# Attention scores with keys on partitions: softmax by pairs of heads

## The edit

Scores stand with 128 keys on partitions and the queries of two heads along the row: four tiles of 128 x 132 for a pair. K is now the stationary operand of the score products and the queries move. A key's norm is a number of its partition, multiplied in by one VectorE operation a pair; the 16 spread products, their split and their copies are gone. Queries are multiplied by their norm in natural layout before they are turned. The peak of a query is taken in two stages: the largest over four tiles by VectorE, two turns on TensorE, the largest over the row; it is then spread over the partitions by two products and subtracted. The exponent works on the whole pair, without a sum; the sums over keys are taken by VectorE over the tiles and by TensorE over the partitions, a step later. The probabilities need no turn. The key sums stand behind the score products, no longer between them. The mix of the last four heads goes in two parts of two heads. One more buffer of raw weights (ROOT_RAW) waits for the turned queries and no longer for the last scores. Some buffers move in the memory map.

```diff
+MIX_PARTS = [1] * (GROUPS - 1) + [2]
+MIX_UNIT = {}
+for _g in range(GROUPS):
+    for _part in range(MIX_PARTS[_g]):
+        MIX_UNIT.update({(_g, _part, n): len(MIX_UNIT) + n for n in range(LT)})
...
-QUERY_TURNS_AFTER = {PAIRS // 2: 0, PAIRS - 1: 1}
+QUERY_TURNS_AFTER = {PAIRS - 2: 0, PAIRS - 1: 1}
...
                 if first == ROOT_RAW:
-                    sp.wait_ge(r_spread, HEADS)
-                    sp.wait_ge(scaled, HEADS)
+                    wait_turn(sp, TURN_Q[GROUPS - 1, 1])
...
             def turn_queries(half, part):
                 pe.wait_ge(dense_taken, DENSE["q"] + (half + 1) * PAIRS // 2)
-                if part:
-                    pe.wait_ge(q_roped, half + 1)
+                pe.wait_ge(q_roped if part else q_scaled, half + 1)
...
+            def score(p):
+                pair = slice(2 * p, 2 * p + 2)
+                if p:
+                    pe.wait_ge(scaled, p)
+                if 2 * p % GROUP == 0:
+                    wait_turn(pe, TURN_Q[2 * p // GROUP, 1])
+                    pe.wait_ge(q_masked, 2 * p // GROUP + 1)
+                def tile(t, i=None):
+                    at = t % 2 * 2 * P
+                    return banks[:, S_BANK + t // 2, at:at + PAIR] if i is None else \
+                        banks[:, S_BANK + t // 2, at + i * TOK:at + (i + 1) * TOK]
                 for t in range(TT):
...
+                    tok = slice(t * P, (t + 1) * P)
+                    pe.matmul(tile(t), kr_hi[:, tok], q_both[:, pair, :], start=t % 2 == 0, stop=False)
+                    pe.matmul(tile(t), kr_lo[:, tok], q_mask[:, 2 * p % GROUP:2 * p % GROUP + 2, :], start=False, stop=False)
+                    if t == 0:
+                        pe.matmul(tile(t)[0:TOK], edge_r[:, TOK:], edge_r[:, 0:TOK].unsqueeze(1).to_broadcast([P, 2, TOK]),
+                                  start=False, stop=False)
+                for i in range(2):
+                    h = 2 * p + i
+                    pe.wait_ge(k_split, h + 1)
+                    for t in range(TT):
+                        tok = slice(t * P, (t + 1) * P)
+                        mm = three(tile(t, i), (kT_hi[:, h % K_RING, tok], kT_lo[:, h % K_RING, tok]),
+                                   (qn_hi[:, h, :], qn_lo[:, h, :]), False, i == 1 and t % 2 == 1)
+                    mm.then_inc(scores_done, 1)
+            def turn_peaks(p):
+                n = TURN_PEAKS[p]
+                pe.wait_ge(peaks_ready, p + 1)
                 open_turn(n)
-                for t in range(TT):
-                    mm = pe.transpose(banks[:, turn_bank(n), t * TOK:(t + 1) * TOK],
-                                      scores[0:TOK, h % 2, t * P:(t + 1) * P], ident[0:TOK, 0:TOK])
+                for i in range(2):
+                    mm = pe.transpose(banks[0:TOK, turn_bank(n), i * P:(i + 1) * P], tile_peak[:, i * TOK:(i + 1) * TOK],
+                                      ident[:])
+                if p:
+                    mm = sum_rows(p - 1, turn_bank(n))
                 mm.then_inc(turned, 1)
...
+            def sum_rows(p, bank):
+                pe.wait_ge(tiles_summed, p + 1)
+                for i in range(2):
+                    mm = pe.matmul(banks[0:TOK, bank, SUM_COL + i:SUM_COL + i + 1], tile_sum[:, i * TOK:(i + 1) * TOK],
+                                   ones[:, 0:1], start=True, stop=True)
+                return mm
+            def spread_shift(p):
+                bank = turn_bank(TURN_PEAKS[p])
+                pe.wait_ge(peak_rounded, p + 1)
+                for i in range(2):
+                    at = SHIFT_COL + i * TOK
+                    mm = pe.matmul(banks[:, bank, at:at + TOK], peak[0:TOK, 2 * p + i:2 * p + i + 1].to_broadcast([TOK, P]),
+                                   ident_r[0:TOK, 0:TOK], start=True, stop=True)
+                mm.then_inc(shift_spread, 1)
...
+            def mix(g, part):
+                if part == 0:
+                    pe.wait_ge(c_split, TT)
+                    if g:
+                        pe.wait_ge(values_taken, g)
+                pe.wait_ge(probs_split, 2 * g + (part + 1 if g == GROUPS - 1 else 2))
+                to = mix_columns(g, part)
                 for n in range(LT):
-                    if n >= 2:
-                        pe.wait_ge(mix_split, g * LT + n - 1)
+                    m = MIX_UNIT[g, part, n]
+                    if n >= 2 or part:
+                        pe.wait_ge(mix_split, m - 1)
                     for t in range(TT):
                         still = slice(n * P, (n + 1) * P)
-                        mm = three(banks[:, n % 2, 0:GROUP * TOK], (c_hi[:, t, still], c_lo[:, t, still]),
-                                   (pT_hi[:, t, :], pT_lo[:, t, :]), t == 0, t == TT - 1)
+                        mm = three(banks[:, n % 2, to], (c_hi[:, t, still], c_lo[:, t, still]),
+                                   (pT_hi[:, t, to], pT_lo[:, t, to]), t == 0, t == TT - 1)
                     mm.then_inc(mix_done, 1)
...
             pe.wait_ge(consts_r, 2)
             for p in range(STEPS):
+                before = p - PEAK_LAG
+                if p > PEAK_LAG:
+                    turn_peaks(before)
                 if p < PAIRS:
                     keys(2 * p)
+                if p == PEAK_LAG:
+                    turn_peaks(before)
+                if p == STEPS - 1:
+                    embed(0, range(2))
+                if p > PEAK_LAG:
+                    spread_shift(before)
+                if p < PAIRS:
+                    keys(2 * p + 1)
+                if p == PEAK_LAG:
+                    spread_shift(before)
                 if p == 0:
                     turn_queries(1, 0)
...
                 if p in Y_AT:
                     turn_y(Y_AT[p], TURN_Y[Y_AT[p]])
                 if 0 <= p - SCORE_LAG < PAIRS:
...
+                    score(p - SCORE_LAG)
+                if p < PAIRS:
                     for m in range(2 * TT):
                         key_sum(p, m)
+                if p == 0:
+                    turn_queries(1, 1)
                 if p in VALUE_AT:
-                    pe.wait_ge(r_copied, min(HEADS, 2 * p))
                     values(VALUE_AT[p])
                 if p in MIX_AT:
-                    mix(MIX_AT[p], min(HEADS, 2 * p))
+                    for part in range(MIX_PARTS[MIX_AT[p]]):
+                        mix(MIX_AT[p], part)
                 if p == STEPS - 1:
                     embed(0, range(2, CHUNKS))
+            open_turn(TURN_ROWS)
+            sum_rows(PAIRS - 1, turn_bank(TURN_ROWS)).then_inc(turned, 1)
...
+            def exponent(p):
+                g = 2 * p // GROUP
+                wait_turn(act, TURN_PEAKS[p])
+                act.activation(scores[:], scores[:], ACT.Exp).then_inc(exp_done, 1)
+                act.wait_ge(exp_done, p + 1)
+                if g and 2 * p % GROUP == 0:
+                    act.wait_ge(mix_done, MIX_UNIT[g - 1, 0, LT - 1] + 1)
+                act.activation(pT_hi[:, :, pair_columns(p)], scores[:], ACT.Copy).then_inc(probs_hi, 1)
...
+            def query_norms(half):
+                hs = slice(half * HEADS // 2, (half + 1) * HEADS // 2)
+                dve.wait_ge(dense_taken, DENSE["q"] + (half + 1) * PAIRS // 2)
+                dve.tensor_scalar(var_q[own, hs], ss_q[own, hs], QKH * EPS, None, ALU.add).then_inc(var_ready, 1)
             def rotate_queries(half):
                 n = HEADS // 2
                 hs = slice(half * n, (half + 1) * n)
-                dve.wait_ge(dense_taken, DENSE["q"] + (half + 1) * PAIRS // 2)
+                dve.wait_ge(root_ready, Q_ROOT + half + 1)
+                dve.tensor_tensor(q_raw[own, hs, :], q_raw[own, hs, :],
+                                  scale_q[own, hs].unsqueeze(2).to_broadcast([TOK, n, QKH]), ALU.mult).then_inc(q_scaled, 1)
+                dve.wait_ge(q_scaled, half + 1)
...
+            def rest_of_probs(p):
+                to = pair_columns(p)
+                dve.wait_ge(probs_hi, p + 1)
+                dve.tensor_tensor(pT_lo[:, :, to], scores[:], f32(pT_hi[:, :, to]), ALU.subtract).then_inc(probs_split, 1)
+                dve.tensor_reduce(tile_sum[:], scores[:].rearrange("p t n -> p n t"), AX.X, ALU.add).then_inc(
+                    tiles_summed, 1)
...
+            def scale_scores(p):
+                dve.wait_ge(root_ready, K_ROOT + p + 1)
+                dve.wait_ge(scores_done, 2 * p + 2)
+                if p:
+                    dve.wait_ge(probs_split, p)
+                    dve.wait_ge(tiles_summed, p)
+                src = banks[:, S_BANK:S_BANK + 2, :].rearrange("p b (t n) -> p (b t) n", t=2)[:, :, 0:PAIR]
+                dve.tensor_tensor(scores[:].rearrange("p t (h q) -> p t h q", h=2), src.rearrange("p t (h q) -> p t h q", h=2),
+                                  r_k[:, p % 2, :].rearrange("p (h t) -> p t h", h=2).unsqueeze(3).to_broadcast(
+                                      [P, TT, 2, TOK]), ALU.mult).then_inc(scaled, 1)
```

(118 more changed lines are left out.)

117 lines of the change are left out of this document (38 added, 79 removed).

## The computation

```python
def mla_mixer(u, w_in, q_norm_g, kv_norm_g, w_q_up, w_kv_up, qn_g, kn_g, w_out, cos, sin):
    ...
    q = (rmsnorm(c_q, q_norm_g) @ w_q_up).reshape(bsz, s_len, N_HEADS, QK_HEAD)
    kv = (rmsnorm(c_kv, kv_norm_g) @ w_kv_up).reshape(bsz, s_len, N_HEADS, QK_NOPE + V_HEAD)
    k_nope, v = kv[..., :QK_NOPE], kv[..., QK_NOPE:]
    ...
    q = apply_rope_tail(rmsnorm(q, qn_g), cos, sin)
    k = apply_rope_tail(rmsnorm(k, kn_g), cos, sin)
    o = causal_block_attention(q, k, v).reshape(bsz, s_len, ATT_WIDTH)
    return (jax.nn.silu(gate) * o) @ w_out
```

## Where the time went without the edit

| what | before |
|---|---|
| time of three executions | 671.43, 671.96, 714.25 us |
| their median | 671.96 us |
| span of the profiled execution, slowest core (3) | 689.4 us |
| span of the profiled execution, all cores | 664.2 to 689.4 us |
| span of core 0, from which the rows below come | 668.0 us, mean granted clock 0.977 |
| busy on core 3: PE, PEld, DVE, ACT, POOL | 634.3, 471.9, 527.9, 480.9, 46.2 us |
| moved by DMA | 185.11 MB, mean 269 GB/s |
| core 0, 180 to 280 us: PE, DVE, ACT | 99.3, 55.8, 64.5 us busy of 100 |

### Its profile

The page is one execution under the profiler, slowest core; times in us unless marked ns, Lnnn a source line. Parts: engine busy times, 40 slices in busy tenths (PEclk is TensorE's granted clock), DMA queues, the critical chain, the costliest instruction groups (busy, mean ns, idle before and its releaser), DMA issues.

```text
span 689.4 us, 8604 instructions; the slowest of 8 cores (664.2 to 689.4 us)
## 1 busy us (share of the span) xinstructions
PE 634.3 (92%) x3364; PEld 471.9 (68%) x3364; DVE 527.9 (77%) x556; ACT 480.9 (70%) x543; POOL 46.2 (7%) x32
## 2 busy tenths in 40 slices
PE   8999999989999999999999998898998987778785
PEld 8998565668898988866666555665766664656454
DVE  4977988774545353678998997989889887978876
ACT  6866877964655454677678775868676777876685
POOL 0001100021000000010000650000000000000000
PEclk9999999986788887889999999999999999999999
DMA  8985999992101137669989999999999999999992
GB/s 251 316 287 182 278 334 327 319 338 84 62 1 64 60 123 244 213 199 311 350 277 320 318 331 325 325 344 345 342 343 316 342 341 342 345 328 335 343 344 93
DMA packets 29511, 185.11 MB, mean 269 GB/s; under 512 B 3296, under 2 KB 4192, under 8 KB 9120
## 3 DMA queue, kind: packets, MB, share of 16 engines
q1 hardware_dynamic: 29184, 184.40, 80.6%
q10 hardware_dynamic: 288, 0.16, 0.1%
HBM read 184.03 MB, written 0.52 MB: 268 GB/s over the span
## 4 chain that ended last, share of the span: by engine, by line
PE 63%; DVE 14%; DMA 13%; ACT 7%; issue 2%; POOL 1%; ACTq 0%; POOLq 0%; DVEq 0%
PE banks L552 16%; PE banks L554 16%; PE banks L553 16%; DVE w_lo L1266 10%; DMA w_raw<-in_w_ple 7%; ACT w_hi L943 5%; PE banks L736 4%; DMA w_raw<-in_w_e 3%; DMA w_raw<-in_w_bout 3%; PE banks L615 2%; PE banks L616 2%; PE banks L706 2%; PE banks L878 1%; PE banks L568 1%; PE banks L723 1%
## 5 line engine op out<-in xcount | busy, mean ns | idle before, releaser
L1266 DVE TENSOR_TENSOR w_lo<-w_raw,w_hi 128x2048 fp32r<-128x2048 f32 (+2 forms) x108 | 237.8, 2215 | 52.7 <-ACT w_hi L943 52.5
L943 ACT ACTIVATE w_hi<-w_raw 128x2048 fp32r<-128x2048 f32 (+2 forms) x108 | 199.7, 1853 | 59.6 <-PE banks L554 35.0
L615 PE MATMUL banks<-w_hi,u_both 128*128 128x512 f32 x192 | 81.5, 424 | 27.9 <-DVE w_lo L1266 27.4
L616 PE MATMUL banks<-w_lo,u_both 128*128 128x512 f32 x192 | 78.0, 406 | 0.0
L1266 DVE TENSOR_TENSOR w_lo<-latent_raw,w_hi 128x2048 fp32r<-128x2048 f32 x28 | 63.9, 2290 | 11.0 <-ACT w_hi L943 10.9
L615 PEld LDWEIGHTS banks<-w_hi,u_both 128*128 128x128 f32 x192 | 37.3, 194 | 46.3 <-DVE w_lo L1266 24.1
L1266 DVE TENSOR_TENSOR w_lo<-key_raw,w_hi 128x2048 fp32r<-128x2048 f32 x27 | 61.5, 2289 | 5.1 <-ACT w_hi L943 4.9
L943 ACT ACTIVATE w_hi<-key_raw 128x2048 fp32r<-128x2048 f32 x27 | 51.6, 1916 | 19.4 <-PE banks L554 7.4
L943 ACT ACTIVATE w_hi<-latent_raw 128x2048 fp32r<-128x2048 f32 x28 | 53.6, 1916 | 13.9 <-PE banks L616 5.5
L552 PE MATMUL banks<-w_hi,u_hi 128*66 128x512 f32 x128 | 50.5, 395 | 1.9 <-DVE w_lo L1266 1.9
L554 PE MATMUL banks<-w_hi,u_lo 128*66 128x512 f32 x128 | 50.3, 393 | 0.0
(11 more groups left out here) (282 smaller groups left out, 1400.3 us busy)
## 6 DMA issues: line engine op xcount, KB each, us to landing
w_raw<-in_w_conv SPq DMA_DIRECT2D x36, 1024.0 KB, 11.4
w_raw<-in_w_gate SPq DMA_DIRECT2D x16, 1024.0 KB, 7.8
w_raw<-in_w_ple SPq DMA_DIRECT2D x15, 1024.0 KB, 23.0
latent_raw<-in_w_conv SPq DMA_DIRECT2D x14, 1024.0 KB, 11.2
key_raw<-in_w_conv SPq DMA_DIRECT2D x14, 1024.0 KB, 11.6
latent_raw<-in_w_ple SPq DMA_DIRECT2D x8, 1024.0 KB, 16.0
w_raw<-in_w_bout SPq DMA_DIRECT2D x8, 1024.0 KB, 22.9
w_raw<-in_w_aout SPq DMA_DIRECT2D x7, 1024.0 KB, 6.7
```

The lines of the kernel that those rows point to most:

```text
L615: pe.matmul(dst, still[0][:, k, :], mh, start=k == 0, stop=False)
L616: mm = pe.matmul(dst, still[0][:, k, :], ml, start=False, stop=k == KT - 1)
L943: act.activation(w_hi[:, s % RING, 0:WIDTH[s]], raw_slot(s), ACT.Copy).then_inc(weights_hi, 1)
L1266: dve.tensor_tensor(w_lo[:, s % RING, 0:WIDTH[s]], raw_slot(s), f32(w_hi[:, s % RING, 0:WIDTH[s]]), ALU.subtract).then_inc(weights_split, 1)
```

## A guess before measuring

TensorE was taken to bound the attention stage: +13 us over eight pairs and +4 for the last mix, less three savings of 3 us, summed to +8 us, so 679 us, 8 times in 10 between 659 and 692.

## Timing with the edit

Change in run time: +12.0%.

The kernel became slower: 753.92 us (749.31 to 754.77, 4 runs) against 671.79 us, ratio 1.120, 95% interval 1.117 to 1.123. In the profiled execution the slowest core took 751.8 us, core 0 took 736.1 us. Some cores of some executions of either kernel, the slowest of the new kernel in every one, show a granted clock of 0.81 for part of this stage and end later, so cores without it are compared where there are any. Core 0 has none of it in either profile, and it lost 68.1 us; the kernel, by its slowest core, lost 82. From one execution to the next the same core of the kernel before differed by some 5 us (core 5: 664.2 to 669.5 us).

The account below looks back on a forecast made before the run.

Parts of the forecast that it names:

- TensorE bounds the stage: Attention stage: TensorE issues without a gap at full clock, VectorE and ScalarE have a third to spare; losses pass on.
- One slot of weights fetched much earlier: Weight stream: one slot that can be fetched much earlier, 1 MB at 346 GB/s, saves 3 us.
- A short product costs the load of 128 columns: Score products: 33 per pair, about 0.12 us each by scaling 0.06 us for 66-column stationaries, 3.9 us together.
- The small products for peaks, sums and shifts: TensorE work per pair of heads: peaks, row sums and shifts add about 0.6 us.
- Sixteen key sums in a row: Key sums, no longer hidden behind score products: sixteen in a row take 2.6 us per pair.
- the added work per pair: TensorE per pair of heads: 7.1 us in place of 5.4, 1.7 more in each of eight pairs, +13 us.
- cheaper later sums: Key sums after the first ones: cheaper than those, -3 us.
- The last mix in two parts: Last mix, cut in two halves: twice the products at the price of loading, some +4 us.
- Fewer waits for the exponent behind the last keys: Behind the last keys: fewer waits for the exponent, -3 us.
- The strongest way to the other side: 128-column load costs only 0.06 us: scores 2.0 us per pair, last mix nothing more, about 658 us; faster by over 2%: 0.17.
- the sum of +8: Whole kernel: all added and saved terms together make it 8 us slower, forecast 679 us.

## Afterwards

### Why the prediction was wrong

The forecast was 679 us, and the kernel took 753.92. The main cause: TensorE's clock fell to half again and again in the attention stage. On core 0, which lost 68 us, it stood at half for 88 us, against 7 before, which costs about (88 - 7) / 2 = 40 us. Another 16 us are waits of TensorE, 18.6 us against 2.6, most of them for the peaks of the softmax (11.3 us). The rest is work: 0.5 us in each of eight steps and about 5 for the last mix in two parts, 9 us. The sum is 65 of 68, good to some us, as the clock was at half in 4 us of the waits and that is counted twice. The kernel, by its slowest core, lost 82 us; the 14 beyond core 0's loss were not taken apart.

Two parts of the change bring the clock down, each without the other. The kernel before with the new short score products (66 moving columns) and key sums in a row had its clock at half for 54 us and took 38 us more on core 5, with no wait ahead of most falls; with 264 moving columns in place of 66, and the same loads, the clock stayed up and it took 14 more. Over all cores that show no grant of 0.81 that is 692 to 703 us against 678 to 685, with 664 to 668 for the kernel before. Key sums in a row alone left the clock up and took 0.4% more. The new kernel with the old wide score products still waited 24 us, had its clock at half for 47 us, and took 45 more; 17 of the 47 us follow a wait in the middle of the last mix, whose products move only 132 columns since it was cut in two. With both edits, the short products and the spreading of peaks out, 33 us were left on core 5, with 12.1 us of waits for split keys, 9.9 us for peaks and 34 us at half clock; what part of the remaining loss each wait holds wasn't settled, and neither was what the query norm or the memory map add.

Point by point:

- TensorE bounds the stage and what it loses is passed on to the end: right. The stretches after the stage look as before, 68 us later on core 0.
- One slot of weights fetched much earlier gives 3 us back: nothing of it shows. The fetch was issued 58 us ahead of its first use on core 0, against 40 before, and in both kernels that use waited for TensorE and not for DMA.
- A short product costs the load of 128 columns, 0.12 us: right; 0.11 us at the full clock, and 33 of them 3.55 us. The small products for peaks, sums and shifts, put at 0.6 us, took about 0.6.
- Sixteen key sums in a row cost 2.6 us: mis-sized, 1.8 us at the full clock. The row of before from which it came, 2.69 us for 16, was partly at half clock, though core 0 was taken to have the full clock: its grant was 0.93 between 150 and 200 us, and in the chain of the same core the key products right after the sums stood 0.43 us apart, and 0.23 a little later.

```profile
154.90 0.43 PE banks L553
...
159.77 0.23 PE banks L553
```

So the added work per pair was 0.5 us, not 1.7; the 3 us taken off the sum for cheaper later sums were too few. This reading hid the warning as well: the clock had fallen there after a wait of 1.5 us and in a run of sums.

- The last mix in two parts, +4 us: right in kind; 96 products at 0.11 against 48 at 0.12 make 5 us. That its narrower products would also run at half clock behind a wait was not foreseen.
- "Fewer waits for the exponent behind the last keys (-3)": failed, the opposite came. The peak now goes from VectorE to TensorE, back and to TensorE again, and TensorE stops in the middle of a step for it, 5 times and up to 4.7 us; all waits together grew by 16 us. A split of weights that stands ahead in the queues of ScalarE and VectorE makes the longest.
- The step that failed most: every term was priced at the full clock, because the kernel before nearly had it. The clock is not a given of the core but depends on what the kernel issues. That was 40 us where the whole sum came to 8.
- The strongest way to the other side, a load of 128 columns at 0.06 us, didn't come. By the prediction's own terms it ends at about 661 us, not 658: 15 us less for scores and 4 less for the last mix, against the sum of +8.

The Trainium skill, "TensorE: Matmul & The Clock Gate", section "HAM oscillation — how this bites in real kernels", describes a clock that is throttled anew at each wait for DMA in a loop. Of the falls that follow a wait the trace agrees, though here the waits were for VectorE: the key products went from 0.23 to 0.42 us apart soon after a wait of 1.83 us. The run with short products in the kernel before shows the same falls with no wait at all, and there the measurement decides.

### What to carry to other kernels

Before a product is turned round so that the long operand becomes the stationary one, count how many columns still move for each load; ask about the clock as well as the spacing, since the same 33 loads a step cost 38 us in the whole kernel with 66 moving columns and 14 with 264 (core 5). A softmax step that goes through TensorE and back puts the other engines' queues into TensorE's order; place its return far enough behind, and look at what stands ahead of it in those queues. Before taking a price from a row, check the granted clock of that very stretch.

### What the runs showed of the hardware

- The clock can fall while TensorE shows as busy throughout: grants of 0.83 and 0.80 between 200 and 300 us with 50.00 us of 50 busy, in the new kernel without the spreading of peaks. The busy share didn't show it.
- With 128-column loads, 66 moving columns and one-column key sums behind them, in the kernel before, eight cores stood at half clock for 41 to 58 us of the stage; with 264 moving columns and the rest the same, six cores for 0 to 7.
- The same key sums alone, in a row behind products of 512 moving columns, left the clock at 1.00 from 200 to 300 us and cost 0.4% of the time.
- Products with 132 moving columns ran at either clock: 96 of them 0.11 us apart with no wait among them, and 0.21 us apart soon after a wait of 2.3 us in their middle.
- Waits and a low clock can cover for each other: on two cores with the 0.81 grant the waits for split keys were 6.7 and 5.9 us in place of 12.1 on a core without it, presumably because TensorE came later.
